# A two-layer block in split fp32 on one core: three 256-column products of TensorE for every weight block, in place of one of 512 and one of 256 in part of them

### What is the reference?

```python
SEQ, D_MODEL, D_FF = 256, 2048, 5632
# first block: 16 heads of causal attention with forget gates, then a gated FFN with a 3-tap convolution
h = h + fox_mixer(rms_norm(h, mix_norm[0]), fox_w_in, fox_b_f, fox_q_gain, fox_k_gain, fox_w_out)
h = h + conv_ffn(rms_norm(h, ffn_norm[0]), ffn_w_up, ffn_conv_w, ffn_conv_b, ffn_w_down)
# second block: 4 heads of chunked gated linear attention and 8 heads of dilated attention, then a gated FFN
proj = rms_norm_2(x, norm1_g[0]) @ w_in[0]
mix = jnp.concatenate([gla_mixer(...), dilated_mixer(...)], axis=-1)
x = x + mix @ w_out[0]
h2 = rms_norm_2(x, norm2_g[0])
x = x + (jax.nn.silu(h2 @ w_gate[0]) * (h2 @ w_up[0])) @ w_down[0]
```

### Which lines change?

`stretch` no longer has the pair form; every size is a group of blocks for `thirds`. The calls keep the group sizes, apart from those of (longs, shorts) pairs: `SETTLE` is replaced by 6, 6, 6 and the heads' (4, 2), (6, 8) by 4, 6. `half` and `value_half`, which pass a single size of 8, change form through `stretch`. `first_half` stays as it was, with its 512-column products.

```diff
-SETTLE = ((6, 5), (6, 5), (6, 8))
...
             def stretch(pos, blocks, x, *sizes):
 
-                sizes = [size if isinstance(size, (tuple, Thirds)) else (size, size) for size in sizes]
-                at = behind = 0
+                assert sum(sizes) == len(blocks)
+                at = 0
                 for size in sizes:
-                    if isinstance(size, Thirds):
-                        assert behind == at
-                        thirds(pos, blocks[at:at + size.n], x)
-                        at = behind = at + size.n
-                        continue
-                    longs, shorts = size
-                    for k, j, bank_no, kc, opens, closes, free, late in blocks[at:at + longs]:
...
-                        pe.matmul(acc[bank_no][:, :], w_hi, x[:, kc, :, :].rearrange("p a s -> p (a s)"), start=opens, stop=False)
-                    at += longs
-                    assert behind + shorts <= at
-                    for k, j, bank_no, kc, opens, closes, free, late in blocks[behind:behind + shorts]:
...
-                            mm = pe.matmul(acc[bank_no][:, S:2 * S], w_lo, x[:, kc, 0, :], start=False, stop=closes)
...
-                    behind += shorts
-                assert at == behind == len(blocks)
+                    thirds(pos, blocks[at:at + size], x)
+                    at += size
...
-                stretch(pos, unit_blocks(k0, 1, 0, q_free) + unit_blocks(k0 + 1, 1, 1), xs, 4, Thirds(6), Thirds(6))
+                stretch(pos, unit_blocks(k0, 1, 0, q_free) + unit_blocks(k0 + 1, 1, 1), xs, 4, 6, 6)
...
-                        + value_blocks(k0 + 4, 2 * j, 3, 4, None if j else pair), xs, (4, 2), (6, 8), Thirds(6), Thirds(8))
+                        + value_blocks(k0 + 4, 2 * j, 3, 4, None if j else pair), xs, 4, 6, 6, 8)
...
-                stretch(pos, value_blocks(k0 + 5, 2 * j + 1, 3, 4), xs, 4, Thirds(4))
+                stretch(pos, value_blocks(k0 + 5, 2 * j + 1, 3, 4), xs, 4, 4)
...
-                units(3, 8, 4, *SETTLE, Thirds(6), Thirds(6), Thirds(6))
+                units(3, 8, 4, 6, 6, 6, 6, 6, 6)
...
-                    stretch(Pos(layer.unit_up + 8, 24, i), units(3 * i + 1, 0, 24), xs, 6, *[Thirds(6)] * 31)
+                    stretch(Pos(layer.unit_up + 8, 24, i), units(3 * i + 1, 0, 24), xs, 6, *[6] * 31)
...
-                stretch(pos, blocks, hid2, 6, *[Thirds(6)] * 115, Thirds(4), Thirds(4))
+                stretch(pos, blocks, hid2, 6, *[6] * 115, 4, 4)
```

More of the change, by code:

```diff
@@ L81 @@
 VECTORS = sum(n for _, n in COL.values())
-class Thirds:
-    def __init__(self, n):
-        self.n = n
 class Pos:
@@ L404, in stretch @@
             def stretch(pos, blocks, x, *sizes):
-                sizes = [size if isinstance(size, (tuple, Thirds)) else (size, size) for size in sizes]
-                at = behind = 0
+                assert sum(sizes) == len(blocks)
+                at = 0
                 for size in sizes:
-                    if isinstance(size, Thirds):
-                        assert behind == at
-                        thirds(pos, blocks[at:at + size.n], x)
-                        at = behind = at + size.n
-                        continue
-                    longs, shorts = size
-                    for k, j, bank_no, kc, opens, closes, free, late in blocks[at:at + longs]:
[L416 to L426, removed]
-                        pe.matmul(acc[bank_no][:, :], w_hi, x[:, kc, :, :].rearrange("p a s -> p (a s)"), start=opens, stop=False)
-                    at += longs
-                    assert behind + shorts <= at
-                    for k, j, bank_no, kc, opens, closes, free, late in blocks[behind:behind + shorts]:
[L431 to L435, removed]
-                            mm = pe.matmul(acc[bank_no][:, S:2 * S], w_lo, x[:, kc, 0, :], start=False, stop=closes)
-                        if j == BLOCKS - 1:
-                            mm.then_inc(unit_used, 1)
-                    behind += shorts
@@ L598, in gla_head @@
                 gla_outputs(g - 1)
-                units(1, 3, 4, Thirds(6), Thirds(6))
+                units(1, 3, 4, 6, 6)
                 gla_turn_out(g - 1)
-                units(3, 8, 4, *SETTLE, Thirds(6), Thirds(6), Thirds(6))
+                units(3, 8, 4, 6, 6, 6, 6, 6, 6)
                 gla_intra(g)
-                units(8, 11, 4, 6, Thirds(6), Thirds(4), Thirds(4))
+                units(8, 11, 4, 6, 6, 4, 4)
                 gla_chunk_states(g)
@@ L627, in project @@
                 head_values(last, last + 1, 1, layer.chunk_out)
-                stretch(pos, units(0, 4, 8, {KC - 2: (mix_ready, last), KC - 1: (mix_ready, last + 1)}), mix, *SETTLE, Thirds(6), Thirds(4), Thirds(4))
-                stretch(pos, units(1, 0, 8) + units(2, 0, 8) + units(3, 0, 8), mix, 6, *[Thirds(6)] * 31)
+                stretch(pos, units(0, 4, 8, {KC - 2: (mix_ready, last), KC - 1: (mix_ready, last + 1)}), mix, 6, 6, 6, 6, 4, 4)
+                stretch(pos, units(1, 0, 8) + units(2, 0, 8) + units(3, 0, 8), mix, 6, *[6] * 31)
             def up(layer):
@@ L644, in up @@
                 norm_mean(norm)
-                stretch(pos, units(0, 2, 8, {8 + m: (xs_ready, KC * norm + 8 + m + 1) for m in (0, 7)}), xs, 6, *SETTLE, *[Thirds(6)] * 4)
+                stretch(pos, units(0, 2, 8, {8 + m: (xs_ready, KC * norm + 8 + m + 1) for m in (0, 7)}), xs, 6, 6, 6, 6, *[6] * 4)
                 with pe.Fori(0, (FC // 2 - 1) // 3) as i:
-                    stretch(Pos(layer.unit_up + 8, 24, i), units(3 * i + 1, 0, 24), xs, 6, *[Thirds(6)] * 31)
+                    stretch(Pos(layer.unit_up + 8, 24, i), units(3 * i + 1, 0, 24), xs, 6, *[6] * 31)
             def down(layer):
```

### Where does the old version spend its time?

One profiled execution on the slowest core, in us unless ns is written; L12 is line 12 of the kernel. 1 busy time (PEld: TensorE's weight loads), 2 busy tenths in 40 slices (PEclk: granted clock), 3 DMA queues, 4 the chain that ended last, 5 costly groups with the idle time before them and its releaser, 6 DMA issues.

```text
span 2234.1 us, 48965 instructions
## 1 busy us (share of the span) xinstructions
PE 2222.2 (99%) x18262; PEld 2162.0 (97%) x18262; DVE 1613.4 (72%) x2397; ACT 1216.0 (54%) x1585; POOL 49.9 (2%) x78
## 2 busy tenths in 40 slices
PE   8999999999999999999999999999999999999999
PEld 6999999999999999999989999999999999999999
DVE  8787877888888888555567677777676666665554
ACT  7777765655555555444465577655444444443333
POOL 1111100000000000000000000000000000000000
PEclk9999999999999999999999999999999999999999
DMA  6555555555555555555646555565555555556664
GB/s 231 184 180 187 187 174 194 190 198 193 191 188 197 190 195 192 196 196 192 197 158 191 170 177 168 171 198 194 192 193 191 192 193 197 191 193 201 205 201 141
DMA packets 118631, 422.46 MB, mean 189 GB/s; under 512 B 13773, under 2 KB 15973, under 8 KB 118544
## 3 DMA queue, kind: packets, MB, share of 16 engines
q1 hardware_dynamic: 114048, 413.66, 56.0%
q0 software_dynamic: 2048, 5.42, 1.0%
q10 hardware_dynamic: 2448, 2.11, 0.3%
HBM read 419.01 MB, written 3.70 MB: 189 GB/s over the span
## 4 chain that ended last, share of the span: by engine, by line
PE 99%; DMA 0%; DVE 0%; ACT 0%; SPq 0%; issue 0%
PE acc L458 25%; PE acc L452 25%; PE acc L455 25%; PE acc L427 9%; PE acc L436 4%; PE acc L424 2%; PE acc L433 1%; PE b_val L458 1%; PE b_val L452 1%; PE b_val L455 1%; PE b_score L520 0%; PE b_turn L525 0%; PE b_val L424 0%; DMA xres<-xt 0%; PE b_mean L533 0%; PE b_score L519 0%
## 5 line engine op out<-in xcount | busy, mean ns | idle before, releaser
L793 ACT ACTIVATE w<-raw 128x1024 fp32r<-128x1024 f32 x783 | 825.5, 1059 | 792.1 <-PE acc L458 722.2
L1104 DVE TENSOR_TENSOR w<-raw,w 128x1024 fp32r<-128x1024 f32 x783 | 958.9, 1228 | 375.0 <-ACT w L793 372.4
L458 PE MATMUL acc<-xs,w 128*128 128x256 f32 x3090 | 434.6, 276 | 0.0
L455 PE MATMUL acc<-xs,w 128*128 128x256 f32 x3090 | 434.5, 276 | 0.0
L452 PE MATMUL acc<-xs,w 128*128 128x256 f32 x3090 | 434.5, 276 | 0.0
L458 PEld LDWEIGHTS acc<-xs,w 128*128 128x128 f32 x3090 | 388.8, 188 | 0.0
L452 PEld LDWEIGHTS acc<-xs,w 128*128 128x128 f32 x3090 | 388.8, 188 | 0.0
L455 PEld LDWEIGHTS acc<-xs,w 128*128 128x128 f32 x3090 | 388.8, 188 | 0.0
L1110 DVE TENSOR_REDUCE folded_t<-acc 128x256 f32<-128x512 f32 x324 | 223.0, 688 | 112.2 <-PE acc L458 87.0
L427 PE MATMUL acc<-xs,w 128*128 128x512 f32 x742 | 200.8, 403 | 0.9 <-DVE xs L1127 0.9
L452 PE MATMUL acc<-hid,w 128*128 128x256 f32 x1396 | 196.4, 276 | 0.0
(11 more groups left out here) (235 smaller groups left out, 1909.1 us busy)
## 6 DMA issues: line engine op xcount, KB each, us to landing
raw<-wstream SPq DMA_DIRECT2D x783, 512.0 KB, 3.3
decay_row<-decay_scratch POOLq DMA_DIRECT2D x16, 128.0 KB, 3.4
out<-xres ACTq DMA_DIRECT2D x16, 128.0 KB, 3.0
xres<-xt SPq DMA_DIRECT2D x3, 512.0 KB, 6.4
dist_scratch<-bias_scratch POOLq DMA_DIRECT2D x8, 192.0 KB, 4.4
toeplitz<-dist_scratch POOLq DMA_DIRECT2D x8, 128.0 KB, 4.1
xres<-xt SPq DMA_DIRECT2D x2, 256.0 KB, 3.8
raw<-wstream SPq DMA_DIRECT2D x2, 256.0 KB, 4.3
```

The source lines that it names most:

```text
L455: pe.matmul(acc[bank_no][:, S:2 * S], still, moving, start=False, stop=False)
L458: mm = pe.matmul(acc[bank_no][:, S:2 * S], still, moving, start=False, stop=closes)
L793: act.activation(whi[slot][:, :], raw[slot][:, :], ACT.Copy).then_inc(hi_ready, 1)
L1104: dve.tensor_tensor(wlo[slot][:, :], raw[slot][:, :], whi[slot][:, :], ALU.subtract).then_inc(lo_ready, 1)
```

### How fast was the old version?

| | before |
|---|---|
| median of the runs | 2237.85 us |
| time of the profiled execution | 2235.93 us |
| its span | 2234.1 us |
| TensorE products (PE) | busy 2222.2 us, 99%, x18262 |
| TensorE weight loads (PEld) | busy 2162.0 us, 97% |
| VectorE (DVE) | busy 1613.4 us, 72% |
| ScalarE (ACT) | busy 1216.0 us, 54% |
| share of the chain of waits that ended last | PE 99%, all others together under 1% |
| granted clock of TensorE, mean over the core | 1.00 |
| blocks in the pair form (products of L424 and L427) | 1,084 |
| blocks in three products (products of L452) | 5,180 |
| 512-column products of the first half unit (L676) | 8 |

### Did it help?

The edit cost 3.2% of the run time.

The change makes the kernel slower: the median is 2309.64 us over four runs (2308.99 to 2311.4), against 2237.18 us before, a ratio of 1.032 (95% interval 1.0311 to 1.0336), 72.5 us. The profiled execution spans 2307.2 us, 73.1 us more than before.

What follows compares the result with a forecast made beforehand. TensorE, busy for 99% of the span, was taken to bound the kernel through its products' pitch. The terms -1.6 + 0.8 + 1.0 summed to +0.2 us, no change: 2238 us, range 2233 to 2251, reaching further up for the rival.

Steps and rivals of the forecast that it cites:

- the pitch of the new form: In the 1,084 blocks that change form: three 256-column products at 113 ns each, 340 ns a block, about -1.6 us in all.
- The two prices of a block, 342 and 340 ns: Middle of the heads: 342 ns a block in the old form, 340 ns in the new, a gain of 1 to 2 ns.
- the weight loads show no pause in the heads: Middle of the heads: neither products nor weight loads pause, and the third weight load fits under the products at 113 ns.
- The rival that I named, breaks ahead of each run of pairs: About 100 breaks before old-form runs each lose 0.113 us for fresh weight loads, ending at 2249 us; slower had chance 0.32.
- The start, +0.8 us: At the start, the wait for VectorE's input chunks covers one third of a block's work, not two thirds: about +0.8 us.
- The +0.5 us at the head of each up stage: First blocks of the two up stages wait for chunks as at the start: +0.5 us each, +1.0 us together.

### Why was the prediction wrong?

I had forecast no change (2238 us, 2233 to 2251); it was 72.5 us slower. The main cause: without the 512-column products nearly all of the kernel's 256-column products run 117.8 ns apart and not 113.3 ns, also those that the change did not touch.

- **The step that failed: the pitch of the new form.** A block in the old form is one product of 512 columns and one of 256, in the new form three of 256. I read 113 ns between 256-column products from groups that stood behind groups with 512-column products, and took it as the price of such a product wherever it stands: 340 ns a block for the 1,084 blocks that change form, and no thought for the other 5,180. But the stream of 256-column products has two pitches, 113.3 and 117.8 ns, at the same granted clock of 1.00 and with TensorE as busy, and as long as the weights stay the stationary operand it can keep one of them for hundreds of microseconds. Behind the small products of heads and norms it is mostly slow. The 512-column products were what put it into the fast one, and with them gone all but a few places of the kernel ran slow: 17,743 distances of 116 to 120 ns in place of 899. (17,743 - 899) x 4.45 ns = 75 us; against it, two products at the fast pitch would take 226.7 ns where the long one that they replace took 229 ns, 2.5 us less over the 1,084 blocks, which leaves 72.5 us. That sum comes out so close by luck, as the start has 2.2 us of its own. The cause is shown by two kernels: with 48 of the 1,084 blocks back in the old form, 24 at the head of each layer's up stage, the kernel took 2253.9 us, and 200 us of up held 1,767 products; with one of each 24 long products taken out again, 2309.4 us and 1,701 products.
- **The two prices of a block, 342 and 340 ns, hold at the fast pitch, but a reading beside them was off.** I wrote that the weight loads show no pause in the heads; before, they are busy 38.00 of 40.00 us there (140 to 180 us), and after, 39.72. No run shows that this bears on the loss.
- **The rival that I named, breaks ahead of each run of pairs, had the direction and neither the price nor the mechanism.** I let each of about 100 breaks (small fp32 products, a loop's jump) cost one product's pitch, 0.113 us once, 11 us in all, and gave slower 0.32. The loss is not at the breaks but in the long streams behind them: 18.32 + 9.38 = 27.7 us in one layer's up and down. A loop's jump did not end the fast pitch, and the stream was slow already on the near side of the norm's break at the head of up.
- **A clue lay in the profile of before.** It has groups of 256-column products at 118 ns too (the heads' value units, whose products hold the activations stationary: groups of four start at 306.37, 306.85 and 307.32 us, 0.47 us for four), and the uneven steps of the long products. I saw the 0.47 us and took it for noise of the operands' order. A pitch that differs at the same clock and shape should have been a question.
- **The start, +0.8 us for a wait used by less work and eight more short products, held.** The unit behind the first half unit (8 blocks) went from 3.96 to 4.79 us; with the next unit it was from 6.80 us (13.31 to 20.11) to 7.71 us (14.62 to 22.33), 0.9 us more. Another 1.3 us came ahead of them, from the first half unit, which the change leaves alone: it waited 2.12 us for the VectorE in the trace after and 0.32 us in the trace before.
- **The +0.5 us at the head of each up stage did not come.** TensorE waits there in neither trace. The 16 blocks at the head of layer 0's up stage went from 5.51 us (402.84 to 408.35) to 5.66 us (413.20 to 418.86), 354 ns a block, which is 3 x 117.8 ns.

By the Trainium skill's "TensorE: Matmul & The Clock Gate", section "Back-to-back issue gap", the isolated gap of a product is N / 2.4 + 2.5 ns, which is 262 cycles or 109 ns for 256 columns and 518 cycles or 216 ns for 512. The traces have a weight load ahead of each product, and show 113.3 or 117.8 ns and 229 ns on the mean; here the measurement decides. By the same page, section "Step-by-step: what each phase is for", the weight load and the running product read SBUF over two ports of their own, so that loading the next weights takes no read bandwidth from the product. No run here looks at a port, and none shows whether the two pitches come of load and product meeting at all.

What stays open: what makes the two pitches (the runs show them by their effect only); why four runs of six long products at the head of up ended fast in every execution, while one run of four took 2252.87 to 2311.38 us; what sets the step on which a run of long products begins, which I got wrong for five of eight runs of 1 to 7 long products in the down stage; and why the pitch turns, with no long product near, where the activations become the stationary operand: from fast to slow at 20 of 20 places before, from slow to fast at 24 of 32 after.

### What carries over to other kernels?

A long stream of weight loads and 256-column products, here in fp32r with the weights stationary, can run at one of two pitches, 4% apart, and stay there; so measure the pitch of each stage from the starts of its products, and compare a stage with itself before a change, also where the diff does not touch it. A few 512-column products at the head of a stage can put the stream into the fast pitch, and a run of another length can take it off again, as seven did in the down stage, or leave it slow (55 us here, for one fewer in each of two stages), so sizes of such groups have to be tried with several executions each. A group that looks dearer or cheaper by itself (here 339 to 342 ns a block in either form) may be there for what it does to the work behind it.

### What did the runs show of the hardware that I had not expected?

- 256-column products with a weight load each: 113.3 ns or 117.8 ns apart, no lasting pitch between, at a granted clock of 1.00 (the level of 2.4 GHz); 1,767 or 1,700 products in 200 us.
- 512-column products with a weight load each, the weights stationary: 226, 229 and 232 ns apart in turn once under way, 229 ns on the mean; with the activations stationary 231 and 236 ns in turn, or 233 ns. Where a run with the weights stationary left on a step of 231 or 232 ns, the 256-column products behind went at 113.3 ns in 98 of 103 cases; left on 225 to 230, in none of 67.
- A single 512-column product in a slow stream disturbs the next four or five distances (123, 118, 115, 122 ns, or 119, 118, 118, 115, 122 ns), and then the stream is back at 117.8 ns (eight cases).
- Where the stationary operand changes from the weights to the activations, the pitch of 256-column products turned with no 512-column product near: fast to slow at 20 of 20 places before, slow to fast at 24 of 32 after.
- One kernel took 2252.87, 2282.14, 2309.48 and 2311.38 us in four executions: it is likely, though only the slowest has a trace, that the pitch a stage enters differs from one execution to the next. In two other kernels' traces a run of six long products ended slow in one and fast in the other, though both had issued the same products up to there.
- The operands' place in SBUF, moved by 128 bytes, changed where the heads' streams enter the fast pitch (2,489 distances in place of 1,026) and left the two levels alone.
